# Three search rounds, a query unit, two transposes and a square take other places in the written order of a hybrid attention layer

### Which function is being tuned?

```python
h = rms_norm(x, g_mix); proj = h @ w_in
# A: qkv = silu(causal_conv(qkv)); q, k normalized; chunks of 64: gamma = exp(decay differences)
#    a_mat = strict((beta*k) @ k^T * gamma); t_mat = inverse(eye + a_mat)
#    scan over chunks: v_new = u - w @ S; o = q_dec @ S + qk @ v_new; S = S*last + k_dec^T @ v_new
#    o = rms_norm(o) * silu(z)
# B: score = sum_h w_h * relu(q_idx . k_idx); keep the top 256 keys of a query
#    softmax(q . k - slope * distance) over the kept keys, times v
x = x + concat(A, B) @ w_out
x = x + cross_attention(rms_norm(x), rms_norm(mem))
x = x + (silu(gate) * up) @ w_down          # gate, up from rms_norm(x) @ w_gu
```

### Which lines change?

Only the list of steps is written in another order. Four places are touched, and every engine does the same instructions as before.

1. Rounds 15 to 17 go ahead of the split of unit g6 (the third key unit); rounds 18 and 19 stay behind it.
2. Unit dq0 goes ahead of `k_gram 0`, and the first quarter of g9 with a tap of g8 goes between `k_gram 1` and `k_gram 2`.
3. `dq_tr` and `z_tr` go one place on, each behind one more quarter.
4. `mem_k_sq` goes behind `v 5` and a solve step, `mem_k` behind `s 5` and the next solve step.

```diff
--- before.py
+++ after.py
@@ -225,8 +225,10 @@
     add("mem_norm")
     use("z", 2, hold=True)
     use("z", 3, hold=True)
+    splits(1)
+    some(3)
     splits()
-    some(5)
+    some(2)
     for i in range(4):
         use("g", 4 + i, hold=True)
         add("conv", 4 + i)
@@ -259,8 +261,8 @@
                     + ([("tap", u, k) for k in range(1, 4)] if u else [("tap", 11, 2)])]
     between[-9].append(("dq_out",))
     between[-7].append(("dq_norm",))
-    between[-5].append(("dq_tr",))
-    between[-3].append(("z_tr",))
+    between[-4].append(("dq_tr",))
+    between[-2].append(("z_tr",))
     between += [[], [("q_stats",)]]
 
     def next_of(pieces):
@@ -274,8 +276,9 @@
 
     for _ in range(3):
         next_of(between)
-    between.pop(0)
+    del between[:2]
     use("g", 8, hold=True)
+    use("dq", 0, hold=True)
     add("k_gram", 0)
     add("k_gram", 1)
     add("k_scales", 0)
@@ -284,7 +287,6 @@
     next_of(between)
     add("k_gram", 2)
     add("k_gram", 3)
-    next_of(between)
     add("k_scales", 1)
     masks = [("z1", 0), ("z1", 1), ("y2", 1), ("z2", 0), ("z2", 1), ("y3", 0), ("y3", 1)]
     for part in GDN_PARTS:
@@ -307,12 +309,12 @@
     add("mem_tr", 1)
     add("q_ones")
     halves = [x for i in range(8) for x in memory(i)]
-    halves[15] += [("mem_k_sq",)]
     between = [[], [], halves[0], halves[1] + halves[2]] + [[] for _ in range(24)]
     for i, x in enumerate(halves[3:]):
         between[4 + i * 17 // 12] = x
     between[10] = [("mem_v",)] + between[10]
-    between[22] = [("mem_k",)]
+    between[22] = [("mem_k_sq",)]
+    between[23] = [("mem_k",)]
     between[25] = [("mem_k_tr",)]
     between[26] = [("logits_0", 0)]
     between[27] = [("logits", 0)]
```

### Where does the old version spend its time?

How to read it: one execution, slowest core, us unless ns; L and a number is a source line. 1 busy time by engine, 2 the same in 40 slices (tenths; PEclk the granted TensorE clock), 3 DMA queues, 4 the chain that set the end, 5 groups by cost and what they waited for, 6 DMA issues and landing times.

```text
span 597.0 us, 11399 instructions; the slowest of 8 cores (592.7 to 597.0 us)
## 1 busy us (share of the span) xinstructions
PE 566.4 (95%) x4718; PEld 467.9 (78%) x4718; DVE 399.5 (67%) x613; ACT 349.8 (59%) x543; POOL 48.4 (8%) x86
## 2 busy tenths in 40 slices
PE   8999999999999996999998999989998989999997
PEld 6898887699988885777787877866766778888885
DVE  4963727883243567877788846665555767999994
ACT  6853645668865876344366232234344758988882
POOL 8300000000002000520000001012110000000000
PEclk9999989999999997999999999999999999999999
DMA  8953211028255112221160632030070899999991
GB/s 242 300 148 101 84 36 36 1 75 265 85 171 181 35 37 72 71 71 35 39 216 33 224 131 73 2 142 1 2 282 1 237 324 324 301 343 339 305 355 43
DMA packets 22963, 86.06 MB, mean 144 GB/s; under 512 B 2764, under 2 KB 3839, under 8 KB 22272
## 3 DMA queue, kind: packets, MB, share of 16 engines
q1 hardware_dynamic: 22912, 85.34, 44.5%
HBM read 79.56 MB, written 5.77 MB: 143 GB/s over the span
## 4 chain that ended last, share of the span: by engine, by line
PE 65%; DVE 15%; ACT 11%; issue 5%; DMA 3%; SPq 0%; DVEq 0%; ACTq 0%
PE ps L870 15%; PE ps L872 14%; PE ps L871 14%; PE ps L1114 5%; DVE WS L1778 4%; ACT tally L1557 3%; PE ps L1237 2%; ACT WS L1449 2%; PE ps L1012 2%; DMA WR<-weights 2%; PE ps L1202 2%; DVE xn L1801 2%; PE ps L1054 1%; PE ps L1179 1%; PE ps L1262 1%
## 5 line engine op out<-in xcount | busy, mean ns | idle before, releaser
L1778 DVE TENSOR_TENSOR WS<-WR,WS 128x1024 fp32r<-128x1024 f32 (+1 forms) x127 | 152.2, 1225 | 72.2 <-ACT WS L1449 68.2
L1449 ACT ACTIVATE WS<-WR 128x1024 fp32r<-128x1024 f32 (+1 forms) x127 | 131.4, 1053 | 63.0 <-PE ps L872 53.8
L870 PE MATMUL ps<-WS,HS 128*128 128x256 f32 (+1 forms) x288 | 87.7, 304 | 1.2 <-ACT relu L1548 0.7
L871 PE MATMUL ps<-WS,HS 128*128 128x256 f32 (+1 forms) x288 | 85.7, 298 | 0.0
L872 PE MATMUL ps<-WS,HS 128*128 128x256 f32 (+1 forms) x288 | 85.6, 297 | 0.0
L870 PE MATMUL ps<-HS,WS 128*128 128x512 f32 (+2 forms) x176 | 68.0, 386 | 0.0
L871 PE MATMUL ps<-HS,WS 128*128 128x512 f32 (+2 forms) x176 | 65.3, 371 | 0.0
L872 PE MATMUL ps<-HS,WS 128*128 128x512 f32 (+2 forms) x176 | 65.2, 371 | 0.0
L870 PEld LDWEIGHTS ps<-WS,HS 128*128 128x128 f32 x288 | 55.9, 194 | 4.2 <-DVE WS L1778 1.3
L872 PEld LDWEIGHTS ps<-WS,HS 128*128 128x128 f32 x288 | 55.8, 194 | 1.4
L871 PEld LDWEIGHTS ps<-WS,HS 128*128 128x128 f32 x288 | 55.9, 194 | 1.1
(11 more groups left out here) (343 smaller groups left out, 1072.8 us busy)
## 6 DMA issues: line engine op xcount, KB each, us to landing
WR<-weights SPq DMA_DIRECT2D x126, 512.0 KB, 9.9
X<-xw SPq DMA_DIRECT2D x8, 512.0 KB, 11.0
kd_spill<-kD SPq DMA_DIRECT2D x1, 2048.0 KB, 12.0
vd_spill<-vD SPq DMA_DIRECT2D x1, 2048.0 KB, 9.6
kD<-kd_spill SPq DMA_DIRECT2D x1, 2048.0 KB, 12.1
vD<-vd_spill SPq DMA_DIRECT2D x1, 2048.0 KB, 9.2
M_in<-mem SPq DMA_DIRECT2D x2, 512.0 KB, 5.8
mem_spill<-M_in SPq DMA_DIRECT2D x1, 1024.0 KB, 9.4
```

What stands on the lines that cost most here:

```text
L870: pe.matmul(acc, lhs[1], rhs[0], start=start, stop=False, skip_group_check=True)
L871: pe.matmul(acc, lhs[0], rhs[1], start=False, stop=False, skip_group_check=True)
L1449: return act.activation(dst, src, ACT.Copy, **kw)
L1778: dve.tensor_tensor(s[:, 1, 0:cols], WR[raw_slot(n)][:, 0:cols], s[:, 0, 0:cols].bitcast(F32), ALU.subtract).then_inc(lo_made, 1)
```

### How long did it take before?

| | us |
|---|---|
| runs, median (lowest to highest of 3) | 599.78 (599.16 to 600.98) |
| profiled execution | 598.77 |
| its span, slowest core (7) | 597.0 |
| spans of the eight cores | 592.7 to 597.0 |
| PE busy | 566.4 (95%) |
| DVE busy | 399.5 (67%) |
| ACT busy | 349.8 (59%) |
| POOL busy | 48.4 (8%) |

### What happened to the run time?

New time over old: 0.9895, so faster.

The four runs of the changed kernel took 594.84, 606.21, 605.72 and 594.34 us, with a median of 600.28. In the second and third, as in some runs of the kernel before in the later comparisons and in every run of the experiments on the query's move and on part 2 alone, a die ran at a lower granted clock (where traced, from some 450 us on or later), so such runs are left out of the ratios, and of those experiments only the stretch ahead of this, or the other cores, is read. Against the runs of the kernel before in the same comparison the ratio is 0.9895, with a 95% interval from 0.9855 to 0.9935. The change is faster by about 1%, or 6 us; the forecast was 593.2, and the first and fourth run are 1.6 and 1.1 us above it.

What follows compares the result with a forecast made beforehand. Bound: the slowest core, through g6's weight wait, the silu and the Gram matrices. Core 2 at 596.4 - 5.85 = 590.55 gives -6.45, with parts 3 and 4 -6.55: 592.2 profiled, 593.2 from the median; range 590.8 to 596.5.

Steps and rivals of the forecast that it cites:

- the mark: First gate matmul on TensorE (L1137), forecast at 235.4 us on core 7 and 235.45 on core 2.
- the first rival: Silu ahead of the Gram matrices comes late, at 229.4, because POOL holds DVE for all 4.05 us; time 594.5, chance 0.11.
- The third: Rounds don't fill ScalarE's wait for g6's weight, only dq0 fills idle time; mark 2.2 us earlier, time 597.6, chance 0.04.
- the fourth: Slower: TensorE without its pause gets less clock behind the mark; 0.97 would cost 10.9 us, time 604, chance 0.02.
- The sum for the two parts together: TensorE from the end of unit g8 to the mark: 1.43 + 2.01 + 2.86 + 2.01 = 8.31 us.
- the second rival: Gain spent later, where DVE's solve steps and taps follow closely; if half is lost, time 596.5, chance 0.06.
- all of part 4: Memory keys' square and root moved: the most that could be won from TensorE's waits of 0.88 and 1.38, 2.26 us.

Runs made afterwards that it cites:

- the query's move: Changed kernel with the z transposes back in place, only the query's moved; run twice, no ratio given; memory tokens 92.0 to 94.1 us behind the mark in the second.
- part 2 alone: Kernel before with only the query unit dq0 ahead of the Gram matrices; no ratio given; first Gram matrix to the mark 8.2 to 9.5 us, before 9.8 to 10.65.
- part 1 alone: Kernel before with only the three rounds put ahead of the split of unit g6; ratio to before 0.9861 (0.9812 to 0.9909).
- kernel without part 3: Changed kernel with the query's and z transposes back in their old places; ratio to before 0.9843, and 0.9874 when run again.
- the filled wait: Changed kernel plus ten unused identity matmuls between the halves of the first value transposes; ratio to before 0.9832 (0.9777 to 0.9887).
- part 3 alone: Kernel before with only the query's and z transposes moved one place on; ratio to before 1.0013 (0.9989 to 1.0037).
- the repeat: Changed kernel run once more with no further edit, beside the version with the query's and z transposes back in place; ratio to before 0.9897 (0.9869 to 0.9925).
- the kernel with z moved: Changed kernel with the query's transposes back in their old place, so only z's transposes are moved; ratio to before 0.9881 (0.9844 to 0.9918).

### Why was the prediction right or wrong?

**What bounds.** Right. The wait for g6's weight, the silu behind it and the Gram matrices made one chain, and a gain ahead of the mark reached the end: core 7 passes the mark 8.9 us earlier and ends 6.8 earlier. Some 0.8 of the 8.9 is luck, as core 7 was that much earlier at the split of g5 already. That the stretch behind the mark has a fixed length held only where its order was left alone and the weights came in time.

**Part 1.** Right: 5.43 of idle time gone, the silu at 226.45 against a forecast of 227.2. POOL's products met round 20, and the two small steps took 1.69 (1.88 before); as each takes 0.16 without POOL, its price was 1.37 (1.56 before):

```profile
187.53 0.72 DVE L1875 TENSOR_TENSOR keep<-count,limit 128x1 int32<-128x1 f32 x1 [2.75 <-ACT tally L1559]
188.29 0.97 DVE L1876 SCALAR_TENSOR_TENSOR thr<-keep,thr 128x1 int32<-128x1 int32 x1
```

So the first rival did not come. The third and the fourth did not either: the rounds fill the wait on all cores (0.20 us of it is left on core 5), and the granted clock is 1.00 through the stretch without a pause, and on core 5 from 388 us to the end.

**Part 2.** The sum for the two parts together was right (8.27 for 8.31), but the working put all of it under part 2, where the unit fills a wait. The runs of each alone show the shares: part 1 makes the wait vanish with no unit to fill it, and part 2 adds 0.16; alone, part 2 wins some 1.5.

**Part 3.** This step failed. It took a loss of 0.4, between a gain of 1.15 and a loss of 0.66, "since the idle time of PE there is spent waiting for DVE in any case". The reason was right, and the price of the order too, 0.35. Left out was what follows from the same reason: if DVE sets the end of the wait, taking two waits away in front of it makes the third longer by as much, plus the z transposes that now stand behind it: of the 3.40, 2.54 are the old three waits and 0.50 the z transposes. The prediction had read from the earlier trace rows what a wait of several us does to the clock, 2.3 us beside the wait itself, and did not ask that question of the waits it joined. The true price on core 0 was 1.7 (1.86 against the kernel before), outside the bounds, 1.4 to 1.5 of it the clock.

On core 5 the stretch grew by 4.0, 2.4 more than on core 0. Of this 1.05 lies between the query's transposes and the memory tokens, where its lower clock lasted longer. The rest is not part 3's: 0.6 lies ahead of the query's transposes, behind a weight that ACT waited for (on core 0 it did not), and 0.7 at one of PE's last waits (L1429, 0.95 for 0.23 on core 0), ahead of which ACT had waited four times for a weight, 0.59 to 0.73 us each.

```profile
297.88 1.06 ACT L1451 ACTIVATE WS<-WR 128x1024 fp32r<-128x1024 f32 x1 [1.96 <-DMA WR<-weights]
```

In the kernel before the longest wait for this weight was 1.09, on two cores, and delayed nothing. An earlier mark need not make it late: in the one execution with part 1 alone the mark is as early and the longest wait is 0.64. Why it is longer in the runs with both parts stays open.

**Part 4.** Right in kind and too large: 0.5 forecast, 0.14 to 0.23 measured on the eight cores, between the memory tokens' first matmul and the first logits. The waits of 0.88 and 1.38 give back 0.88 + 0.70; the new 0.42 and 0.71 take 1.13 of it, and the remaining 0.45 is not kept whole.

**The sum.** Forecast for the profiled execution 592.2, measured 594.84. By the cores named: core 2 was to span 590.45 and spans 591.1; but core 5 is the slowest at 593.1. Core 5's mark (235.33) is the one forecast for the slowest core, so the 2.6 us lie behind it: part 3's misjudged clock, a longer one on this core, and the 1.3 behind late weights. The prediction named a growth of this stretch by more than 1 us as a sign of being wrong, and it came on seven of the eight cores (on core 2 by 0.5, from 355.1, the one long value of before). So the second rival, a gain spent later, came half true, by another mechanism than the one named and at about a third of the gain. Two figures of the working do not add up as stated, and neither bears on this: the chances named for faster come to 0.96, not 0.94, and all of part 4 puts the low end of the range at 591.4, not 590.8.

**The better version.** The kernel without part 3 and the one with the filled wait have the shortest stretches behind the mark where no weight is late, 353.7 to 354.4, and the lowest ratios, 0.9843 and 0.9832 beside 0.9895; the intervals overlap, and in the one direct comparison, 0.9874 beside 0.9897, too. That they beat the changed kernel rests on the traces.

### What carries over to other kernels?

When a step is moved off a wait, ask what ends the next wait on that engine: if another engine's chain sets that point, the idle time is not removed but handed on and joined with what is there. Short waits that cost nothing but themselves can cost the clock as well when they are joined, so the price of a move on TensorE has a second term, read from the granted clock behind an equally long wait elsewhere in the same trace. It is paid where TensorE's own work sets the pace behind the wait. And credit for two edits at one wait has to be worked out for each alone.

### What did the runs show of the hardware?

- The fall follows the long wait nearly always, but not always: of 23 waits of 3.35 to 3.43 us at the value transposes (the changed kernel twice and part 3 alone), 20 had the lower clock behind them; on the repeat's core 1 the wait came in two, 1.37 and 1.82, with the same fall. With the three short waits apart (1.15, 0.58, 0.82) no core showed it.
- Single waits of about 2 us went either way: behind 1.93 on core 1 of the kernel with z moved the clock fell, behind 2.06 on its core 0 it did not. In part 2 alone it fell behind 2.52. With a wait of about 1.9 and one of about 0.8 close behind it, the clock fell on all eight cores in both executions with the query moved alone, on one of them behind the first already.
- A fall cost time where TensorE's work sets the end. Behind DVE's step it cost 1.4 to 1.5 us on most cores, and up to 2.8 where it lasted longer (core 3 of the repeat, memory tokens at 94.0 where the filled wait has 91.2); ahead of it, on cores 1 and 5 of the kernel with z moved, nothing that shows at the memory tokens, since the wait for DVE behind it took it up (0.56 for 2.06).
- Useless matmuls in the wait kept the clock at 1.00 on all eight cores, without delaying the work that waited: 1.16 us of the wait were left.
